# Expert rounds of 32 tokens over four column groups, with a ring of twelve 8 KB slots

## What was changed

Every round now has 32 token slots an expert: one expert in the first block, two in the second. The four column groups hold four quarters of the output columns of one expert (or halves for two) in place of different experts. The gather for the next round and its transposes are issued within the current round. The ring has twelve slots of 8 KB, one DMA each; other weights take two slots. TensorE's loop body holds two rounds, those of ScalarE and VectorE one.

```diff
-SLOT = 4096
-RING = 6
+SLOT = 2048
+RING = 12
+ROUND = 6
+GROUP = 4
+W = 32
...
+        def experts_of(which):
+            return 1 if which == 1 else 2
...
+        def second_sources(layer):
+            gate, up = (ins[n][layer].rearrange("g (b e) (p k) n -> e (g b) p (k n)", e=GROUP, p=P)
+                        for n in ("w_gate_2", "w_up_2"))
...
+            at_once = experts_of(which)
+            w = W * at_once
+            n_col = P // w
+            wide = D // n_col
+            blocks = wide // P
+            slots, step = plan.loop(NE // at_once // 2, ROUND * 2)
...
+            def gather():
+                for t in range(NT):
+                    for j in range(n_col):
+                        mm = pe.matmul(G[w * j:w * j + w, 0:wide], sel[:, t, 0:w], xn[:, t, wide * j:wide * j + wide],
+                                       start=(t == 0), stop=(t == NT - 1))
+                mm.then_inc(sems["w_g"], 1)
+            def turn_gathered():
+                for b in range(blocks):
+                    mm = pe.transpose(GT[:, P * b:P * b + P], raw[:, P * b:P * b + P], ident)
+                mm.then_inc(sems["w_gT"], 1)
...
+            def combine():
+                for t in range(NT):
+                    for n in range(n_col):
+                        r = slice(w * n, w * n + w)
+                        out_ = ps[4 + n][:, S * t:S * t + S] if which == 1 else ps[4 + 2 * t + n]
+                        mm = pe.matmul(out_, comb[r, P * t:P * t + P], y_sb[r, 0:S * at_once], start=False, stop=True,
+                                       skip_group_check=True)
+                return mm
+            def up(turn, i, last):
+                out_ = lambda j: U[quadrant(j), 0:2 * P].rearrange("p (u n) -> p u n", u=2)
+                if which == 1:
+                    for piece in range(4):
+                        wt = slot_ready(turn, ROUND * i + piece).rearrange("p (k u q n) -> p k u q n", k=2, u=2, q=4)
+                        for kk in range(2):
+                            k = 2 * piece + kk
+                            for j in range(4):
+                                mm = pe.matmul(out_(j), chosen_rows(k, 0), wt[:, kk, :, j, :],
+                                               start=(k == 0), stop=(k == KD - 1))
+                        if last and piece < 3:
+                            mm.then_inc(sems["piece_used"], 1)
...
+            def round_(turn, i, own, last):
...
+                pe.wait_ge(sems["w_comb_sb"], v + part)
+                pe.wait_ge(sems["w_selg"], v + part)
+                turn_gates()
+                pe.wait_ge(sems["w_got"], v + part)
+                up(turn, i, last)
+                pe.wait_ge(sems["w_sel"], v + (part + 1))
+                gather()
+                pe.wait_ge(sems["w_ysb"], v + part)
+                combine()
+                pe.wait_ge(sems["w_hid"], v)
+                pe.transpose(U[:, 0:P], hid, ident).then_inc(sems["w_ht"], 1)
...
+                pe.wait_ge(sems["w_raw"], v + (part + 1))
+                turn_gathered()
+                pe.wait_ge(sems["w_hsb"], v)
+                down(turn, i, last)
```

More of the change, by code:

```diff
@@ L206, in place, with loop @@
         slot = self.n % RING
-        self.n += 1
+        self.n += 2
         self.loads[slot] += 16 * dmas
         return slot, self.sems[f"piece{slot}"], self.loads[slot]
-    def loop(self, turns, per_turn, dmas, dmas_down):
-        assert per_turn == RING
+    def loop(self, turns, per_turn):
         out = []
         for j in range(per_turn):
-            slot, step = (self.n + j) % RING, 16 * (dmas if j < 4 else dmas_down)
-            out.append((slot, self.sems[f"piece{slot}"], self.loads[slot], step))
-            self.loads[slot] += step * turns
+            slot = (self.n + j) % RING
+            out.append((slot, self.sems[f"piece{slot}"], self.loads[slot] + 16 * (j // RING + 1)))
+        step = 16 * (per_turn // RING)
+        self.loads = [n + step * turns for n in self.loads]
         self.n += turns * per_turn
-        return out
+        return out, step
 DMAS = {"mod": 1, "win": 1, "wout": 1, "win2": 1, "mla": 2, "wout2": 1}
@@ L255, in hybrid_kernel, with piece_at @@
         ring = sb("ring", RING * SLOT).rearrange("p (r n) -> p r n", r=RING)
+        def piece_at(slot, n):
+            return ring[:, slot:slot + 2, :].rearrange("p r n -> p (r n)")[:, 0:n]
         X = sb("X", NT * D).rearrange("p (t d) -> p t d", t=NT)
@@ L333, in hybrid_kernel @@
         sel_gate = work[:, 0:256].rearrange("p (t n) -> p t n", t=NT)
-        sel = work[:, 256:512].rearrange("p (t n) -> p t n", t=NT)
+        sel = work[:, 256:384].rearrange("p (t n) -> p t n", t=NT)
         comb = work[:, 512:768]
[L336 to L342, removed]
+        now = work[:, 768:776]
+        silu_sb, hid, hidT = work[:, 800:928], work[:, 928:1056], work[:, 1056:1184]
+        y_sb = work[:, 1440:1952]
+        raw = work[:, 1952:2464]
+        got = work[:, 2464:2976]
         junk = arena[:, 3584:4608]
@@ L417, in w_cols @@
         def w_cols(slot, width):
-            return ring[:, slot, 0:KD * width].rearrange("p (k n) -> p k n", k=KD)
+            return piece_at(slot, KD * width).rearrange("p (k n) -> p k n", k=KD)
         def start_piece(sp, slot, sem, piece, layer):
@@ L441, in start_piece @@
                              ins["w_uq_2"][layer].rearrange("(k p) n -> p k n", p=P)).then_inc(sem, 16)
[L442 to L451, removed]
-            with sp.Fori(0, turns) as turn:
[L453 to L468, removed]
@@ new lines, in start_piece, with expert_loads @@
+                sp.dma_start(piece_at(slot, 2560)[:, 1536:2560], ins["w_ukv_2"][layer]).then_inc(sem, 16)
+        def expert_loads(sp, plan, sources):
+            base, turns, rounds = plan.n, sources[0].shape[0], len(sources) // ROUND
+            slots, _ = plan.loop(turns, len(sources))
+            with sp.Fori(0, turns) as turn:
+                for j, (src, (slot, sem, _)) in enumerate(zip(sources, slots)):
+                    sp.wait_ge(sems["piece_used"], turn * len(sources) + (base + j - RING + 1))
+                    src = src[bass.ds(turn, 1)][0]
+                    dst = ring[:, slot, :]
+                    if len(src.shape) == 3:
+                        dst = dst.rearrange("p (k n) -> p k n", k=src.shape[1])
+                    sp.dma_start(dst, src).then_inc(sem, 16)
@@ new lines, in first_sources @@
+        def first_sources():
+            up = ins["w_expert_up"][0].rearrange("(g e) (k p) n -> e g p k n", e=GROUP, p=P)
+            down = ins["w_expert_down"][0].rearrange("(g e) (k p) n -> e g p k n", e=GROUP, p=P)
+            out = []
+            for e in range(GROUP):
+                out += [up[e][:, :, 2 * i:2 * i + 2, :] for i in range(4)]
+                out += [down[e][:, :, 2 * i:2 * i + 2, :] for i in range(2)]
+            return out
+        def second_sources(layer):
+            gate, up = (ins[n][layer].rearrange("g (b e) (p k) n -> e (g b) p (k n)", e=GROUP, p=P)
+                        for n in ("w_gate_2", "w_up_2"))
+            down = ins["w_down_2"][layer].rearrange("g (b e) (k p) n -> e (g b) p k n", e=GROUP, p=P)
+            out = []
+            for e in range(0, GROUP, 2):
+                out += [gate[e], up[e], gate[e + 1], up[e + 1], down[e], down[e + 1]]
+            return out
@@ L655, in out_projection_pe @@
                 slot = piece_ready((kind, j))
-                w = ring[:, slot, 0:4 * D].rearrange("p (k n) -> p k n", k=4)
+                w = piece_at(slot, 4 * D).rearrange("p (k n) -> p k n", k=4)
                 if j == 0:
@@ L888, in each_batch, with each_round @@
-        def each_batch(eng, at, which, round_, before=None):
-            nb = batch_of(which)[0]
+        def experts_of(which):
+            return 1 if which == 1 else 2
+        def each_round(eng, at, which, per_turn, round_):
+            n_rounds = NE // experts_of(which)
             eng.wait_ge(*at("ranked"))
[L894 to L899, removed]
+            with eng.Fori(0, n_rounds // per_turn) as turn:
+                for i in range(per_turn):
+                    own = turn * per_turn + i
+                    n = eng.value_load(extra[0:1, bass.ds(own, 1)], min_val=0, max_val=7)
@@ L900, in each_batch @@
                     with eng.If(n > 0):
                         with eng.Fori(0, n):
[L902 to L914, removed]
+                            round_(turn, i, own, False)
@@ L919, in experts_pe, with quadrant @@
+                    round_(turn, i, own, True)
+        def quadrant(j):
+            return slice(W * j, W * j + W)
+        U, Y, G, GT = ps[0], ps[1], ps[2], ps[3]
         def experts_pe(pe, at, plan, which, part):
@@ new lines, in experts_pe, with slot_ready @@
+            w = W * at_once
[3 more added lines that the diff above has]
+            slots, step = plan.loop(NE // at_once // 2, ROUND * 2)
+            def slot_ready(turn, j):
```

(125 more changed lines are left out.)

240 lines of the change are left out of this document (68 added, 172 removed).

## The computation

```python
def expert_block(args):            # first block: hidden 512
    xb, e = args
    g, u = jnp.split(xb @ w_up[e], 2, axis=-1)      # w_up[e]: 1024 x 1024
    return (jax.nn.silu(g) * u) @ w_down[e]         # w_down[e]: 512 x 1024
...
for g in range(N_GROUPS):          # second block, two layers: hidden 256
    a = jnp.einsum('nd,edf->nef', t, w_gate[g])     # 1024 x 256 per expert
    b = jnp.einsum('nd,edf->nef', t, w_up[g])
    hid = jax.nn.silu(a) * b * combine[:, g, :, None]
    y = y + jnp.einsum('nef,efd->nd', hid, w_down[g])
```

## The kernel as it stood

| | |
|---|---|
| time, median of 3 runs | 1835.53 us (1834.31 to 1838.47) |
| the profiled execution | 1836.74 us, its span 1835.0 us |
| TensorE (PE) products busy | 1550.9 us, 85% |
| VectorE (DVE), ScalarE (ACT) busy | 453.4 us, 400.8 us |
| DMA | 477.30 MB, mean 260 GB/s |
| chain that ended last | PE 66%, DMA 14%, DVE 8%, DMA queue of SyncE (SPq) 7% |

### One profiled run, no edit

The page is one execution under the profiler, slowest core; times in us unless marked ns, Lnnn a source line. Parts: engine busy times, 40 slices in busy tenths (PEclk is TensorE's granted clock), DMA queues, the critical chain, the costliest instruction groups (busy, mean ns, idle before and its releaser), DMA issues.

```text
span 1835.0 us, 20256 instructions
## 1 busy us (share of the span) xinstructions
PE 1550.9 (85%) x7433; PEld 705.2 (38%) x7434; DVE 453.4 (25%) x1278; ACT 400.8 (22%) x778; POOL 41.7 (2%) x80
## 2 busy tenths in 40 slices
PE   3999987889999999999979788777788887888674
PEld 2555444343333333333327444222226544332221
DVE  0103356432121212121222513111112523121111
ACT  1101224122222222222222412121212412222111
POOL 2000201000000000000000000000000000000000
PEclk9899969979999999999989888897999997998888
DMA  9857300229999999858582224999975321779995
GB/s 319 308 200 276 114 2 1 105 87 405 410 410 410 410 410 410 344 220 329 220 331 92 92 97 163 397 392 396 393 263 212 138 63 45 275 283 392 395 393 205
DMA packets 174249, 477.30 MB, mean 260 GB/s; under 512 B 8465, under 2 KB 18958, under 8 KB 174014
## 3 DMA queue, kind: packets, MB, share of 16 engines
q1 hardware_dynamic: 171136, 468.61, 66.9%
q0 software_dynamic: 2160, 6.51, 1.3%
q10 hardware_dynamic: 910, 1.59, 0.3%
HBM read 474.71 MB, written 1.97 MB: 260 GB/s over the span
## 4 chain that ended last, share of the span: by engine, by line
PE 66%; DMA 14%; DVE 8%; SPq 7%; issue 2%; ACT 2%; ACTq 0%; DVEq 0%; POOL 0%
PE psum L979 16%; DMA ring<-in_w_down 10%; PE psum L1006 9%; PE psum L929 6%; PE psum L941 6%; SPq L460 6%; PE psum L1638 5%; PE psum L662 5%; PE psum L1634 3%; DMA ring<-in_w_up 2%; PE psum L1208 2%; PE psum L1196 2%; SPq L467 1%; PE psum L542 1%; PE psum L1242 1%
## 5 line engine op out<-in xcount | busy, mean ns | idle before, releaser
L979 PE MATMUL psum<-ring,arena 128*32 128x512 f32 (+2 forms) x2304 | 413.0, 635 | 64.0 <-DMA ring<-in_w_up 62.0
L979 PEld LDWEIGHTS psum<-ring,arena 128*32 128x32 f32 (+2 forms) x2304 | 124.4, 128 | 343.5 <-issue 290.6
L1006 PE MATMUL psum<-ring,arena 128*32 128x512 f32 (+2 forms) x1152 | 211.4, 640 | 52.0 <-DMA ring<-in_w_down 43.3
L929 PE MATMUL psum<-arena 128*128 128x512 f32 x320 | 169.4, 635 | 3.2 <-DVE arena L1069 3.2
L1115 DVE TENSOR_TENSOR arena<-arena,psum 128x256 f32<-128x256 f32 (+1 forms) x37 | 20.4, 551 | 502.5 <-ACT arena L1045 502.5
L941 PE MATMUL psum<-xn,arena 128*128 128x512 f32 x296 | 133.3, 593 | 1.5 <-DVE arena L1090 1.5
L1006 PEld LDWEIGHTS psum<-ring,arena 128*32 128x32 f32 (+2 forms) x1152 | 59.1, 127 | 173.3 <-issue 106.8
L1045 ACT ACTIVATE arena<-psum 128x256 f32<-128x256 f32 (+1 forms) x37 | 18.0, 487 | 411.3 <-PE psum L979 411.3
L1638 PE MATMUL psum<-ring,hT 128*128 128x512 f32 x224 | 97.7, 593 | 0.0
L929 PEld LDWEIGHTS psum<-arena 128*128 128x128 f32 x320 | 54.2, 197 | 100.8 <-issue 95.2
L1067 DVE COPY arena<-psum 128x512 f32<-128x512 f32 x40 | 27.6, 691 | 252.2 <-PE psum L929 252.2
(11 more groups left out here) (329 smaller groups left out, 1441.6 us busy)
## 6 DMA issues: line engine op xcount, KB each, us to landing
ring<-in_w_expert_up SPq DMA_DIRECT2D x128, 1024.0 KB, 9.8
ring<-in_w_expert_down SPq DMA_DIRECT2D x64, 1024.0 KB, 12.2
ring<-in_w_gate SPq DMA_DIRECT2D x64, 1024.0 KB, 14.2
ring<-in_w_up SPq DMA_DIRECT2D x64, 1024.0 KB, 14.3
ring<-in_w_down SPq DMA_DIRECT2D x32, 2048.0 KB, 16.8
ring<-in_w_mod SPq DMA_DIRECT2D x12, 2048.0 KB, 14.6
ring<-in_w_in SPq DMA_DIRECT2D x6, 2048.0 KB, 9.1
ring<-in_w_out SPq DMA_DIRECT2D x6, 2048.0 KB, 13.4
```

Source lines behind the costliest of these rows:

```text
L929: return pe.matmul(ps[4 + 2 * t + n], comb[:, P * t:P * t + P], y_sb[:, 512 * n:512 * n + 512], start=False, stop=True, skip_group_check=True)
L979: mm = pe.matmul(out_, gotT[:, k, its], rhs, start=(k == 0), stop=(k == KD - 1))
L1006: mm = pe.matmul(ps[n][its, :], hidT[:, k, its], view[:, e, kk, 512 * n:512 * n + 512], start=(k == 0), stop=(k == chunks - 1))
```

## Forecast, written ahead of the run

TensorE was taken to limit the first block's loop and DMA the second's, with DMA limiting both after. Savings of 79 us and twice some 27, about 133 together, gave 1702 us, 8 in 10 between 1655 and 1760.

## On the chip

The edit saved 3.4% of the run time.

The changed kernel takes 1773.51 us (median of 4 runs, 1768.81 to 1774.93) against 1834.92 us for the kernel before in the same comparison: ratio 0.9664, 95% interval 0.9632 to 0.9696. It is about 61 us faster, where 133 us were forecast.

What follows compares the result with a forecast made beforehand.

Steps and rivals of the forecast that it cites:

- extra rounds would hide: First block's loop: extra rounds of 32 tokens fit in 4 us of slack and the ring's 12.6 MB, adding no time.
- own rounds forecast at 11 us: First block: up-product 3.7 us, down 1.9, gather, combination and transposes 3 to 4, waits 2; about 11 us a round.
- the cushion that was counted: First block's loop: the ring's 12.6 MB, loaded ahead, counted in full as cover for extra rounds.
- these loops as loads plus start and end: Second block's loops: 88.1 MB at 397 to 410 GB/s, 215 to 222 us, plus 15 to 18; some 27 saved, twice.
- The rest of the sum: Expert loops: first from 551 to 472 us, 79 saved; each second loop from 262, some 27 saved; together about 133.
- Halved streaming as the reason for the first loop: First block's loop: TensorE's streaming halves, up-product about 3.7 us, so DMA becomes the limit and 79 us are saved.
- one of its two supports: First block's up-product: 32 products of 128 columns were said to need 3.70 us already, supporting about 3.7 for 256.
- The feared other side: Expert loops: chain through one PSUM set, lower clock, rounds of 16 us, about 1975 us; chance of slower 0.10.

## Looking back

### Why the prediction was right in its direction and wrong in its size

**What made the kernel 61 us faster.** The main cause lies in the first block's loop, which went from 562.1 to 520.3 us. It no longer waits for TensorE (busy 39.4 of 40 us in a stretch before, 28.4 after) but for the DMA, at 410 GB/s before and after. Its steady turn is no shorter for that (30.6 us before for two experts, 30.7 at 410 GB/s after); what it gained is that extra rounds run in part beside the DMA. With the counts of extra rounds set to zero in both kernels, so that tokens beyond an expert's slots are left out, that loop took 503.1 us before and 487.5 after. So 26.2 of its 41.8 us lie in the extra rounds, which cost 59.0 us before and 32.8 after, and 15.6 in the own rounds. These 15.6 us are not gained on the loads, which took some 465 us in both kernels without extra rounds, but mainly behind them: after the last weights had landed, the kernel before still had 26.9 us of the loop to do and the changed one 12.5. Another 22.5 us come from the second block's two loops (268.5 and 281.5 us before, 256.9 and 270.6 after), and there the cause is the length of the runs in which weights are loaded: with 2 KB runs put back alone the loops took 270.3 and 280.3 us, and the kernel 1800.5 us in place of 1773.5.

**The step that failed: extra rounds would hide** in the slack that each expert's loading leaves to TensorE and in the ring's 12.6 MB. With no extra rounds at all the changed kernel took 1690.9 us, 82.7 us less. In the first loop they cost 32.8 us. The slack itself was sized nearly right (15.3 us of loading, against own rounds forecast at 11 us that took 10.0 to 10.5 where TensorE set the pace). But the extra rounds don't come evenly: in the first loop 8 of the 9 fall on three of the last eight experts. While an expert's extra rounds run, at 8.46 us each, its weights keep six of the twelve slots, and only the other six can be filled: 6.29 MB, 15.3 us at 410 GB/s, half of the cushion that was counted. Three or four extra rounds are longer than that, and the DMA runs dry: no load was issued from 752.6 to 781.4 and from 829.2 to 856.3 us, and 14 to 15 us after each last issue the rate fell from 410 GB/s to nothing. The two gaps are worth some 30 us of loading, nearly all of the 32.8. With the same nine rounds spread over the experts, mostly one to every third, the DMA moved 410 GB/s from 740 to 860 us and that loop took 489.8 us: 2.3 us for the nine, against 32.8.

**The second block's extra rounds had no term at all** in the forecast, which took these loops as loads plus start and end, 235 us each (230 to 240). Without extra rounds they took 241.2 and 240.4 us, with them 256.9 and 270.6: another 15.7 and 30.2 us. In the first of the two loops the extra rounds stand in the last two pairs of experts, where few loads are left to run beside them, in the second in the first four pairs, where the ring is still full.

**The rest of the sum came out near by luck.** Without extra rounds the kernel was 11 us under the forecast of 1702 us, but two errors offset each other in that. The three loops before were taken as 551 and twice 262 us, 1075 in all, and took 1112.1; the last of them, 281.5 us, was not read. The loops after were taken as 942 us, and took 969.1 even without extra rounds. Their loads were sized rightly or nearly so (465 us against 460 in the first block, 216 against 215 to 222 in the second), but start and end together took 22 us in the first loop, not 12, and 25 us in the second, not 15 to 18. The DMA's rate in the second block's loops, 417 to 419 GB/s, was a little better than the 397 to 410 forecast.

**Halved streaming as the reason for the first loop:** the size of the up-product was forecast at 3.7 us and measured at 3.59, but one of its two supports was misread. The row of 3.70 us with 128 columns, from the modulation in the kernel before, is 64 products and not 32 (128 records, two to a product), so it set no floor; half of the 7.00 us for 512 columns was the right guide. And own rounds would have kept up with the DMA, or nearly, without halving. With every product of the first block streamed twice, and no extra rounds nor their code, a round took 14.4 us on average between 561 and 590 us, still under the 15.3 us of its weights; the first loop took 484.1 us and the kernel 1684.1 us, no more than the 1690.9 us with single products and no extra rounds. That run lacked the branch over the extra rounds too; with it such a round would take an estimated 15.1 to 15.5 us (own rounds of 10.04 and 10.43 us, and some 5.1 for the second streaming), about the time of its weights. So own rounds had little or no need of the halving. It can matter where TensorE sets the pace, as in bursts of extra rounds; how much it is worth there was not measured.

**The feared other side** (rounds of 16 us at a lower clock) did not come: the granted clock in the first loop did fall, from 1.00 to 0.83 between 660 and 700 us, where TensorE was busy 28.4 of 40 us, but an own round stayed below the time of its weights, and in the bursts the clock was at 0.96 to 1.00.

### What to carry to other kernels

Slack in each turn hides extra work only as far as the part of the buffer reaches that the extra work does not itself hold: ask where the data put the extra work, and what it keeps in the buffer meanwhile, before counting its average. When a loop's limit passes from an engine to the DMA, its turn may be no shorter at all; what is won is what the engine can do beside it, and then the DMA's own rate, here the length of its runs, is the next thing to improve. Count the instructions of a loop's body whenever an edit makes it longer.

### What the runs showed of the hardware

**Run length and rate.** With the same 1 MB loads, the second block's first loop moved 394 GB/s in 16598 packets with runs of 2 KB for the gate and up weights, and 418 GB/s in 7529 packets with runs of 8 KB (both from 1150 to 1250 us; the down weights have runs of 4 KB in both). The Trainium skill, in "DMA: Bandwidth & Descriptors", section "Why small descriptors are slow (HBM only)", tells of a fixed cost for each packet. The trace agrees in direction: the rate is 6% lower with the shorter runs, though these are far longer than the 256 B of the page's example.

**A loop's code can be too long to stay loaded.** With 48 products more in each of the four copies of a round that the first block's loop body holds, the instruction queue made 187 loads in place of 35 and TensorE idled 11.6 us ahead of an own round; with the two copies for extra rounds left out it made 30, and the idle time was below 1 us. The Trainium skill, in "Runtime: NRT & Kernel Launch", section "Instruction fetch mechanics", says that instructions come in blocks of 16 KiB and that a taken branch to a block that isn't there must wait for its load. The trace agrees: the 152 added loads brought 2.49 MB, 16.4 KB each.

**Small products cost what their columns cost.** On four column groups, 32 products in fp32 took 7.00 us with 512 columns and 3.59 us with 256, and 64 products took 3.70 us with 128, so 1.85 us for 32: down to 128 columns there was no floor here. All of these ran at a granted clock of 1.00. Near the start of the kernel before, at a clock of 0.50 (1.2 GHz), 32 products with 128 columns took 3.64 us, twice as long:

```profile
42.38 3.64 PE psum L1570 x64
```
